# Sample selection in four segments on 128 partitions, merged; turned key numbers mapped to physical rows on 128 partitions in the first tile group

## The edit

The scores of a row are laid out as four segments of 512 keys, each segment on 32 partitions of its own (the last with the 4 new keys). 32 rounds select 256 candidates in every segment at once. Two levels of merging follow: pairs of descending lists are compared element by element against the reversed other list, the first level is sorted again in eight steps, the second leaves a set without an order. TensorE turns the selected key numbers (not the physical rows) 40 steps after the indexer's last step, still in the "a" group, and no longer waits for the copy. VectorE maps the turned numbers to physical rows on 128 partitions, reading them in PSUM. The steps of the gathered rows begin at chunk 2 of the "b" group, not at chunk 7.

```diff
             yield
 
         def vector_scores(dve):
-            for c in range(n_idx_units // NP):
+            nc.vector.memset(score[0:P - R, TN:TN + NQ], TAKEN)
+            dlink(nc.vector.tensor_copy(pages_f, pages_i))
+            dlink(nc.vector.tensor_tensor(out=page_step[:, :, 1:NPG], in0=pages_f[:, :, 1:NPG], in1=pages_f[:, :, 0:NPG - 1],
+                                          op=ALU.subtract))
+            nc.vector.tensor_scalar(page_step[:, :, 1:NPG], page_step[:, :, 1:NPG], -1.0, float(PG), ALU.add, ALU.mult)
+            dlink(nc.vector.tensor_scalar(page_step[:, :, 0:1], pages_f[:, :, 0:1], float(PG), None, ALU.mult))
+            nc.vector.tensor_copy(step_r.rearrange("p j (b q) -> p j b q", q=NQ),
+                                  page_step.rearrange("p b j -> p j b").unsqueeze(3).broadcast_to([P, NPG, NB, NQ]))
+            for c in range(SEGS):
                 dve.wait_ge(weighted, NP * (c + 1))
-                nc.vector.tensor_copy(score[:, c * TN:(c + 1) * TN], ps_c[0:R, :]).then_inc(score_copied, 1)
+                nc.vector.tensor_copy(score[c * R:(c + 1) * R, 0:TN], ps_c[0:R, :]).then_inc(score_copied, 1)
             dve.wait_ge(weighted, n_idx_units + 1)
-            dlink(nc.vector.tensor_tensor(out=score[:, PAST:PAST + NQ], in0=ps_c[0:R, 0:NQ], in1=fut_s, op=ALU.add))
-
-        def vector_topk_sample(dve, i0, i1):
-
-            for i in range(i0, i1):
-                dlink(nc.vector.max(top8, score))
-                dlink(nc.vector.max_index(sel_idx[:, 8 * i:8 * i + 8], top8, score))
-                dlink(nc.vector.match_replace(score, top8, score, TAKEN))
-
-        def vector_physical(dve):
-
-            dlink(nc.vector.tensor_copy(sel_f, sel_idx))
-            dlink(nc.vector.tensor_copy(pages_f, pages_i))
+            dlink(nc.vector.tensor_tensor(out=score[P - R:P, TN:TN + NQ], in0=ps_c[0:R, 0:NQ], in1=fut_s, op=ALU.add))
+
+        def keep_larger(n, mine_v, mine_i, out_v, out_i):
+
+            other_v, other_i = low_v[0:n, ::-1], low_i[0:n, ::-1]
+            nc.vector.tensor_tensor(out=wins[0:n, :], in0=mine_v, in1=other_v, op=ALU.is_ge)
+            if out_v is not None:
+                nc.vector.tensor_tensor(out=out_v, in0=mine_v, in1=other_v, op=ALU.max)
+            dlink(nc.vector.tensor_tensor(out=step_i[0:n, :], in0=mine_i, in1=other_i, op=ALU.subtract))
+            dlink(nc.vector.tensor_tensor(out=step_i[0:n, :], in0=step_i[0:n, :], in1=wins[0:n, :], op=ALU.mult))
+            return nc.vector.tensor_tensor(out=out_i, in0=step_i[0:n, :], in1=other_i, op=ALU.add)
+
+        def sort_merged(n):
+
+            half, src = KSEL_S // 2, 0
+            while half:
+                split = lambda v: v[0:n, :].rearrange("p (g two x) -> p g two x", two=2, x=half)
+                v, i, dv, di = split(sort_v[src]), split(sort_i[src]), split(sort_v[1 - src]), split(sort_i[1 - src])
+                a, b, ia, ib = v[:, :, 0, :], v[:, :, 1, :], i[:, :, 0, :], i[:, :, 1, :]
+                flat = lambda t: t[0:n, 0:KSEL_S // 2].rearrange("p (g x) -> p g x", x=half)
+                w, d = flat(wins), flat(step_i)
+                nc.vector.tensor_tensor(out=w, in0=a, in1=b, op=ALU.is_ge)
+                nc.vector.tensor_tensor(out=dv[:, :, 0, :], in0=a, in1=b, op=ALU.max)
+                nc.vector.tensor_tensor(out=dv[:, :, 1, :], in0=a, in1=b, op=ALU.min)
+                dlink(nc.vector.tensor_tensor(out=d, in0=ia, in1=ib, op=ALU.subtract))
+                dlink(nc.vector.tensor_tensor(out=d, in0=d, in1=w, op=ALU.mult))
+                nc.vector.tensor_tensor(out=di[:, :, 0, :], in0=ib, in1=d, op=ALU.add)
+                dlink(nc.vector.tensor_tensor(out=di[:, :, 1, :], in0=ia, in1=d, op=ALU.subtract))
+                half, src = half // 2, 1 - src
+            return src
+
+        def vector_topk_sample(dve):
+
+            for i in range(KSEL_S // 8):
+                top = best[:, 8 * i:8 * i + 8]
+                dlink(nc.vector.max(top, score))
+                dlink(nc.vector.max_index(best_u[:, 8 * i:8 * i + 8], top, score))
+                dlink(nc.vector.match_replace(score, top, score, TAKEN))
+            dlink(nc.vector.tensor_copy(best_i, best_u))
+            at_seg = lambda v, g: v[g * R:(g + 1) * R, :]
+            for to, g in ((0, 1), (1, 3)):
+                nc.vector.tensor_copy(at_seg(low_v, to), at_seg(best, g))
+                last = nc.vector.tensor_scalar(at_seg(low_i, to), at_seg(best_i, g), float(TN * g), None, ALU.add)
+            dlink(last)
+            nc.vector.tensor_copy(at_seg(best, 1), at_seg(best, 2))
+            dlink(nc.vector.tensor_scalar(at_seg(best_i, 1), at_seg(best_i, 2), float(TN * 2), None, ALU.add))
+            n = 2 * R
+            dlink(keep_larger(n, best[0:n, :], best_i[0:n, :], sort_v[0][0:n, :], sort_i[0][0:n, :]))
+            src = sort_merged(n)
+            nc.vector.tensor_copy(low_v[0:R, :], sort_v[src][R:n, :])
+            dlink(nc.vector.tensor_copy(low_i[0:R, :], sort_i[src][R:n, :]))
+            keep_larger(R, sort_v[src][0:R, :], sort_i[src][0:R, :], None, sel_f).then_inc(reached("sel_ready"), 1)
+            dve.wait_ge(*at("sel_ready"))
 
             nc.vector.tensor_scalar(pen_q[0:R, 0:KSEL_S], sel_f, float(PAST), NEG, ALU.is_ge, ALU.mult)
-            nc.vector.tensor_scalar(pen_q[0:R, KSEL_S:KSEL_S + NQ], score[:, PAST:PAST + NQ], TAKEN, NEG,
-                                    ALU.not_equal, ALU.mult)
-            dlink(nc.vector.tensor_scalar(sel_f, sel_f, float(PAST - 1), None, ALU.min))
-            dlink(nc.vector.tensor_tensor(out=page_step[:, 1:NPG], in0=pages_f[:, 1:NPG], in1=pages_f[:, 0:NPG - 1],
-                                          op=ALU.subtract))
-            dlink(nc.vector.tensor_scalar(page_step[:, 1:NPG], page_step[:, 1:NPG], -1.0, float(PG), ALU.add, ALU.mult))
-            dlink(nc.vector.tensor_scalar(page_step[:, 0:1], pages_f[:, 0:1], float(PG), None, ALU.mult))
-            dlink(nc.vector.tensor_scalar(phys_f, sel_f, page_step[:, 0:1], None, ALU.add))
+            for j in range(NQ):
+                last = nc.vector.tensor_scalar(new_hit[:, j, :], sel_f, float(PAST + j), None, ALU.is_equal)
+            dlink(last)
+            new_pen = pen_q[0:R, KSEL_S:KSEL_S + NQ]
+            dlink(nc.vector.tensor_reduce(out=new_pen, in_=new_hit, axis=AX.X, op=ALU.max))
+            dlink(nc.vector.tensor_scalar(new_pen, new_pen, 0.0, NEG, ALU.is_equal, ALU.mult))
             for h in range(1, H):
                 nc.vector.tensor_copy(pen_q[h * R:(h + 1) * R, :], pen_q[0:R, :])
-            for j in range(1, NPG):
-                dlink(nc.vector.tensor_scalar(sel_term, sel_f, float(PG * j), page_step[:, j:j + 1], ALU.is_ge, ALU.mult))
-                add = nc.vector.tensor_tensor(out=phys_f, in0=phys_f, in1=sel_term, op=ALU.add)
-                if j < NPG - 1:
-                    dlink(add)
-            add.then_inc(reached("phys_ready"), 1)
-            yield
-            dve.wait_ge(*at("phys_turned"))
-            nc.vector.tensor_copy(phys_u, ps_c[:, PC_O:PC_O + 2 * R].rearrange("p (c r) -> p c r", c=2)).then_inc(reached("phys_u_ready"), 1)
-            yield
-
-        sel_term = place(W_OFF + PAST + NQ, [KSEL_S], R)
+
+        def vector_physical(dve):
+
+            dve.wait_ge(*at("sel_turned"))
+            dlink(nc.vector.tensor_scalar(sel_t, ps_c[:, PC_O:PC_O + 2 * R], float(PAST - 1), None, ALU.min))
+            of_rows = lambda v: v.rearrange("p (c r) -> p c r", c=2)
+            for j in range(NPG):
+                step = step_r[:, j:j + 1, :].broadcast_to([P, 2, R])
+                last = nc.vector.scalar_tensor_tensor(out=of_rows(terms[:, j, :]), in0=of_rows(sel_t), scalar=float(PG * j),
+                                                      in1=step, op0=ALU.is_ge, op1=ALU.mult)
+            dlink(last)
+            dlink(nc.vector.tensor_reduce(out=base_t, in_=terms.rearrange("p j x -> p x j"), axis=AX.X, op=ALU.add))
+            nc.vector.tensor_tensor(out=phys_u.rearrange("p c r -> p (c r)"), in0=base_t, in1=sel_t, op=ALU.add
+                                    ).then_inc(reached("phys_u_ready"), 1)
 
         def tensor_physical(pe):
-            pe.wait_ge(*at("phys_ready"))
-            prompt_sums_read(pe)
+            pe.wait_ge(*at("sel_ready"))
             for c in range(2):
-                last = nc.tensor.transpose(ps_c[:, PC_O + c * R:PC_O + (c + 1) * R], phys_f[:, c * P:(c + 1) * P], ident[0:R, 0:R])
-            last.then_inc(reached("phys_turned"), 1)
-            pe.wait_ge(*at("phys_u_ready"))
+                last = nc.tensor.transpose(ps_c[:, PC_O + c * R:PC_O + (c + 1) * R], sel_f[:, c * P:(c + 1) * P], ident[0:R, 0:R])
+            last.then_inc(reached("sel_turned"), 1)
             yield
 
 
@@ -1024,7 +1082,7 @@
             yield
 
...
         def tensor_gather(pe):
-            yield from hosted_pause(1 + R)
+            yield from hosted_pause(R)
...
         def scalar_gather(act):
```

(52 more changed lines are left out.)

## What the kernel has to compute

```python
I = indexer_scores(iq, i_w, ik_all, kpos[None, :] <= tpos[:, None])      # 8 x 4 x 2052
top_k = min(TOPK_MAX, (past + T) // 4)                                   # 256
_, idx = lax.top_k(I, top_k)
valid = idx <= tpos[None, :, None]
in_past = (idx < past)[..., None, None]
pidx = jnp.minimum(idx, past - 1)
phys = jax.vmap(lambda pt, i: pt[i])(page_table, pidx // PAGE_SIZE)
off = pidx % PAGE_SIZE
kg = jnp.where(in_past, c_k[phys, off], gather_rows(k, nidx))            # and vg in the same way
a_out = sparse_attend(q, kg, vg, valid).reshape(B, T, DSA_W)
```

## Where the time went without the edit

| | before |
|---|---|
| time, median of 3 | 1782.84 us |
| span of the profiled execution | 1775.9 us |
| TensorE busy | 1619.1 us (91%) |
| VectorE busy | 844.4 us (48%) |
| ScalarE busy | 542.9 us (31%) |
| GpSimd busy | 676.8 us (38%) |
| VectorE in the chain that ended last | 21% of the span |
| granted TensorE clock, 600 to 640 us | 0.71 |
| TensorE busy, 600 to 640 us | 20.1 of 40 us |

### Profiler output for the unedited kernel

The page is one execution under the profiler, slowest core; times in us unless marked ns, Lnnn a source line. Parts: engine busy times, 40 slices in busy tenths (PEclk is TensorE's granted clock), DMA queues, the critical chain, the costliest instruction groups (busy, mean ns, idle before and its releaser), DMA issues.

```text
span 1775.9 us, 20778 instructions
## 1 busy us (share of the span) xinstructions
PE 1619.1 (91%) x7679; PEld 1236.6 (70%) x7679; DVE 844.4 (48%) x1374; ACT 542.9 (31%) x859; POOL 676.8 (38%) x446
## 2 busy tenths in 40 slices
PE   6899999999999499999999999999846889699995
PEld 5677775577799377777668887887615555477773
DVE  6500010199999736675574536533117666501114
ACT  5512223322122043323333333243304444322221
POOL 3655541133333246676545444533201111033331
PEclk9999999999999799999999999999966988899997
DMA  6545541233244357676534454443751553732222
GB/s 215 166 116 142 159 121 36 64 110 104 79 119 120 103 171 255 200 221 204 187 110 146 133 187 134 124 136 90 256 153 47 172 172 113 289 106 83 82 82 102
DMA packets 137716, 249.00 MB, mean 140 GB/s; under 512 B 26549, under 2 KB 59305, under 8 KB 134341
## 3 DMA queue, kind: packets, MB, share of 16 engines
q10 hardware_dynamic: 66928, 122.86, 22.2%
q1 hardware_dynamic: 54058, 73.02, 12.8%
q0 software_dynamic: 16640, 51.92, 10.2%
HBM read 204.09 MB, written 43.66 MB: 140 GB/s over the span
## 4 chain that ended last, share of the span: by engine, by line
PE 66%; DVE 21%; DMA 4%; ACT 4%; issue 2%; POOL 1%; ACTq 1%; SPq 0%; DVEq 0%; POOLq 0%
PE acc L457 11%; PE acc L459 11%; PE acc L458 11%; DVE arena L886 4%; DVE arena L887 4%; DVE keep L885 4%; PE acc L445 3%; PE acc L446 3%; PE acc L453 3%; PE ps_c L1082 3%; PE acc L454 3%; PE acc L455 3%; PE ps_c L2209 2%; PE ps_a L1773 1%; DMA arena<-z_prompt 1%
## 5 line engine op out<-in xcount | busy, mean ns | idle before, releaser
L408 POOL TENSOR_TENSOR w_lo<-w_raw,w_hi 128x1024 fp32r<-128x1024 f32 (+1 forms) x200 | 466.5, 2332 | 784.1 <-ACT w_hi L404 783.9
L457 PE MATMUL acc<-w_hi,x_hi 128*128 128x512 f32 (+1 forms) x1216 | 473.7, 390 | 21.9 <-DVE keep L913 18.2
L459 PE MATMUL acc<-w_hi,x_lo 128*128 128x512 f32 (+1 forms) x1216 | 464.3, 382 | 0.0
L458 PE MATMUL acc<-w_lo,x_hi 128*128 128x512 f32 (+1 forms) x1216 | 463.3, 381 | 0.0
L404 ACT CAST w_hi<-w_raw 128x1024 fp32r<-128x1024 f32 (+1 forms) x200 | 204.2, 1021 | 764.2 <-PE acc L446 722.4
L457 PEld LDWEIGHTS acc<-w_hi,x_hi 128*128 128x128 f32 x1216 | 229.2, 189 | 86.3 <-issue 18.5
L459 PEld LDWEIGHTS acc<-w_hi,x_lo 128*128 128x128 f32 x1216 | 228.8, 188 | 44.9
L458 PEld LDWEIGHTS acc<-w_lo,x_hi 128*128 128x128 f32 x1216 | 229.4, 189 | 41.9 <-issue 0.7
L445 PE MATMUL acc<-w_hi,x_hi 128*64 128x512 f32 (+1 forms) x368 | 142.2, 387 | 0.0
L446 PE MATMUL acc<-w_lo,x_hi 128*64 128x512 f32 (+1 forms) x368 | 141.7, 386 | 0.0
L453 PE MATMUL acc<-x_hi,w_hi 128*128 128x512 f32 x256 | 105.8, 413 | 2.1 <-DVE arena L1022 2.1
(11 more groups left out here) (468 smaller groups left out, 2155.4 us busy)
## 6 DMA issues: line engine op xcount, KB each, us to landing
w_raw<-in_w_in ACTq DMA_DIRECT2D x136, 512.0 KB, 3.7
w_raw<-in_w_out ACTq DMA_DIRECT2D x32, 512.0 KB, 3.5
z_prompt<-z_tile ACTq DMA_DIRECT2D x52, 256.0 KB, 2.3
arena<-z_prompt SPq DMA_DIRECT2D x4, 2088.0 KB, 11.3
w_raw<-in_w_mem_kv ACTq DMA_DIRECT2D x16, 512.0 KB, 4.2
arena<-q_sample POOLq DMA_DIRECT2D x32, 256.0 KB, 4.0
w_raw<-in_w_in ACTq DMA_DIRECT2D x16, 300.0 KB, 3.0
x_in<-in_x_prompt SPq DMA_DIRECT2D x4, 1024.0 KB, 5.1
```

Of the source, the lines that this page charges most:

```text
L408: nc.gpsimd.tensor_tensor(out=w_lo[:, c % 2, :, 0:w], in0=w_raw[:, c % RAWS, :, 0:w], in1=w_hi[:, c % 2, :, 0:w].bitcast(F32), op=ALU.subt ...
L457: nc.tensor.matmul(acc[m][:, 0:w], xh, wh, start=first, stop=False)
L458: nc.tensor.matmul(acc[m][:, 0:w], xh, wl, start=False, stop=False)
L459: last = nc.tensor.matmul(acc[m][:, 0:w], xl, wh, start=False, stop=end)
```

## Forecast, written ahead of the run

TensorE, busy 1619.1 us, was taken as the bound. Some 25 us won less 20 for the new wait, clock and gathers leaves 5; 4 to 5 more from the turning waits gave 1773 us, range 1760 to 1786 us.

## Measured

The edit hardly moved the run time (-0.17%).

The kernel after the change takes 1777.35 us, the median of 20 runs (1775.22 to 1786.28); the kernel before takes 1780.61 us in 20 runs on the same occasions. The ratio is 0.9983 with a 95% interval of 0.9975 to 0.9992: faster by 3.3 us, or 0.2%. The forecast was 9.5 us less, nearly three times as much. The time lies inside the forecast's range, but a gain of 0.18% by the medians is just under the 0.2% that the forecast counted as a change.

A forecast was written before the change was run, and what follows sets the result against it.

The forecast's parts named there:

- the two main stops: TensorE's old waits near 596 us, some 25 us to win, and its new wait near 438 us, about 14 us plus 2.
- Only idle or slow-clocked time of TensorE can be won, about 25 us at one place: Chunk 5, first tile, last input group, near 596 us: waits of 4.4 and 18.2 us, about 3 us at half clock.
- the old stop: TensorE near 596 us waits for VectorE's mapping and copy of the turned numbers; some 25 us were to be won.
- 32 rounds fall from 227 to 74 us, and the selection is ready near 452 us: VectorE's selection from 351.3 us: shorter scans, new merge of 17 and 6 us, 4 us held; together 101 us.
- Some operations were expected to be held by GpSimd's weight splits: In VectorE's new merge, a few operations would be held by GpSimd's weight split, costing 4 us.
- TensorE asks near 438 us and waits 14 us, with 2 more for the clock: At the first part of a tile's last chunk, TensorE would stand about 14 us for the selection; clock costs 2.
- 4 us for the first "b" tile, where gathers start five chunks earlier: First tile of the last group: GpSimd waits for stored sample rows, prompt preparation gets between the gathers; 4 us charged.
- The turning behind the old stop wins 4 to 5 us, because VectorE is less crowded: Behind the old stop, the turning waits, lengthened by the crowded VectorE, should shrink by some 4 to 5 us.

## Afterwards

### Why the prediction had the two main stops right and the gain too high

The main cause of the small outcome is a new stop of TensorE. The change removed the old one, worth 25.7 us, but asks for the selected numbers 87 us after the last scores, when VectorE needs 101 us for them. TensorE stood 14.3 us and then ran at 1.2 GHz for nearly 4 us; with that, 16.9 us were lost again. The sums here come from the starts of the 200 weight splits, each less its start in the kernel before. With the asking alone put 25 us later the kernel took 1758.58 us against 1777.35 us (and against 1779.48 us of the kernel before), and the later stretches kept what was won. A second cost came from the earlier gathers, 9.8 us in the first "b" tile. With these alone put back to chunk 7 it was gone there and the kernel took 1771.84 us.

Point by point:

- *Only idle or slow-clocked time of TensorE can be won, about 25 us at one place.* Right: the stretch of the old stop gave back 25.7 us. 134.6 us less of busy VectorE became 3.3 us less of time.
- *32 rounds fall from 227 to 74 us, and the selection is ready near 452 us.* Right: a scan takes 0.70 us and the merge ended at 452.4 us. Some operations were expected to be held by GpSimd's weight splits, and two of the 56 sorting operations were. One of 0.28 us took 2.47 us when it started 0.17 us after a split, and it ended 0.14 us behind the split. In the kernel after (timeline: start, duration):

```profile
431.99 0.28 DVE L922 TENSOR_TENSOR arena<-arena 64x128 f32<-64x128 f32 x1
432.02 2.50 POOL L408 TENSOR_TENSOR w_lo<-w_raw,w_hi 128x1024 fp32r<-128x1024 f32 x1 [3.99 <-ACT w_hi L404]
432.19 2.47 DVE L923 TENSOR_TENSOR arena<-arena 64x128 f32<-64x128 f32 x1
```

  The Trainium skill, page "SBUF — State Buffer", section "Who interferes with whom", says that a VectorE instruction with two SBUF inputs contends with a GpSimd instruction that reads SBUF. It calls the shared pair of ports an exclusive lock, and the order of issue decides which of the two is blocked. By that rule L923 is held to the end of the split, near 434.5 us; the trace agrees, with 434.66 us.
- *TensorE asks near 438 us and waits 14 us, with 2 more for the clock.* Right: it waited 14.3 us, and lost 16.9 us in all.
- *4 us for the first "b" tile, where gathers start five chunks earlier.* This is the step that failed. The mechanism was named, GpSimd waiting for the stored sample rows inside its weight stream, but its length was not worked out. It measured 9.8 us (8.5 us by TensorE's own matmuls, of which 5.8 us were waiting and most of the rest low clock). The chain in the trace is this: the last "a" tile is stored, loaded back (5.1 us), added and rotated by VectorE (6.4 us, its first addition held to 3.5 us), and stored again; that ends at 595.6 us, and GpSimd had been ready at 586.5 us. Before the third row's gathers it waited another 3.2 us for the first row's scores. The term was 5.8 us too small; the whole sum was off by 4.9 us by the splits and by 6.2 us by the medians.
- *The turning behind the old stop wins 4 to 5 us, because VectorE is less crowded.* The size was right (4.9 us), the reason wrong. TensorE waited for ScalarE at the first prompt block. At the second one it had waited 4.3 us for VectorE, and that wait went too, but another took its place, as told below. The gate's table load and activation, 1.6 us, moved with the rows' steps out of the way; TensorE's wait fell from 3.4 to 1.5 us, and from 645 to 650 us the granted clock was 1.00 (2.4 GHz) where it had been 0.50 (1.2 GHz). With the rows at chunk 7 the wait was back at 3.8 us. So the early start costs 9.8 us and returns nearly 4. By the medians its net cost was 5.5 us, and only 2.2 us, within the spread of the runs, where the turning also came later.
- *Not forecast:* the row scores now finish earlier, and with them the softmax and the first row sums. TensorE does five of the 32 row sums, 80 matmuls, beside the second prompt block; before the change it did them at the end of the "b" group. So the first stretch takes 5.1 us more and the end takes 5.8 us less. Here are the row-sum matmuls alone, in the kernel before and in the kernel after (length, TensorE busy and count, weight loads and count, granted clock of the stretch, DMA share, GB/s):

```profile
850.00:950.00 100.00, 7.36 (x64) 7.76 (x64) 0.95 0.47 138
1150.00:1250.00 100.00, 11.77 (x103) 12.29 (x102) 1.00 0.39 117
```

```profile
850.00:950.00 100.00, 16.57 (x144) 17.46 (x144) 0.99 0.44 128
1150.00:1250.00 100.00, 3.68 (x32) 3.88 (x32) 1.00 0.35 109
```

  The waits only changed places. From 840 to 930 us TensorE waited for the prompt rows (4.3 us), the probabilities (2.1 us) and the softmax's maximum (1.9 us); after the change it waits 7.3 us for the maximum and 0.6 us for the probabilities:

```profile
PE ps_a L1207 <- DVE arena L1180: 4.3, 1, 4.3
PE acc L453 <- DVE arena L1022: 2.1, 1, 2.1
PE ps_a L1246 <- DVE keep L1016: 1.9, 1, 1.9
```

```profile
PE acc L453 <- DVE keep L1074: 7.3, 1, 7.3
PE ps_a L1265 <- DVE arena L1080: 0.6, 1, 0.6
```

  Both shifts, 5.1 and 5.8 us, nearly vanish with the rows at chunk 7 (0.6 and 0.0 us), and they cancel.

In sum: 25.7 + 4.9 + 5.8 won, 16.9 + 9.8 + 5.1 given back, 4.6 us net, against 9.5 us forecast. What was a faster selection worth? With both new costs taken out the kernel took 1756.39 us, 23 us under the kernel before. The old, narrow selection with only the copy moved ahead of the sample preparation took 1770.37 us: 9 us without touching the selection, and more than the change brought. The other 14 us came only with the faster selection, asked for later.

What stays open: the mLSTM stage, whose length differed by up to 8 us between profiles of kernels that have the same program in it, was not looked into. Whether the early gathers cost anything once the turning comes later is not settled either.

### What to carry to other kernels

When work moves off a busy engine's path, the time that comes back is set by where the next engine asks for the result: compare the production time with the distance in hosted steps (here 101 us against 87 us), and move the asking first, which cost one constant and brought 19 us. Before a transfer is moved forward on an engine that also feeds the bottleneck, add up the whole chain of store, load and rework to the point where its data are there: here GpSimd stood 9.2 us in front of it. Before speeding an engine up, try what the plain order of its program gives: a copy moved ahead of unrelated work won 9 us here, where scans three times faster won 3 us until their result was asked for later, and then 21 us.

### What the runs showed of the hardware

- The selection scans go with the elements of a partition, and hardly with the number of partitions. MAX8 on 128 partitions took 424 ns for 256 elements (kernel before, L1287) and 695 ns for 512. That line continued to 2052 elements gives an estimate of 2.3 us, and on 32 partitions 2.29 us was measured. Four times fewer elements (516, L935) took 3.3 times less time.
- Sorting operations on views of alternating runs from 128 elements down to single ones took 0.28 us for 128 elements in every step; no stride cost more.
- Behind the stop of 3.8 us the granted clock was 0.74 over the next 5 us, behind the stop of 1.5 us it was 1.00, and behind the one of 14.3 us TensorE worked nearly 4 us at 0.50.
